# A two-layer hybrid decoder step on one core: attention heads as a row of 34 jobs, sample selection by a bitwise search, cache rows in quarter tiles beside gate products

**Trace summary.** One profiled execution on the slowest core, in us unless ns is written; L12 is line 12 of the kernel. 1 busy time (PEld: TensorE's weight loads), 2 busy tenths in 40 slices (PEclk: granted clock), 3 DMA queues, 4 the chain that ended last, 5 costly groups with the idle time before them and its releaser, 6 DMA issues.

```text
span 2577.0 us, 45632 instructions
## 1 busy us (share of the span) xinstructions
PE 2317.9 (90%) x17143; PEld 2129.0 (83%) x17159; DVE 1498.2 (58%) x2234; ACT 795.6 (31%) x1379; POOL 791.7 (31%) x384
## 2 busy tenths in 40 slices
PE   5988999998669999999998889999975899999996
PEld 4965988898339899999998489888953698999995
DVE  3759877779556632132585797777855566132145
ACT  2233343331111432232242443333221125222233
POOL 2410322224213423333542022222331242343440
PEclk9977999999879999999999699999997899999998
DMA  4420222225732312323343022222464232223230
GB/s 117 132 61 10 73 59 59 62 57 184 283 131 65 99 57 83 89 82 90 110 128 88 2 65 56 59 57 57 138 226 193 91 99 73 74 81 88 83 98 35
DMA packets 321366, 238.03 MB, mean 92 GB/s; under 512 B 9560, under 2 KB 309576, under 8 KB 313080
## 3 DMA queue, kind: packets, MB, share of 16 engines
q1 hardware_dynamic: 304424, 154.69, 21.6%
q0 software_dynamic: 12032, 77.07, 7.6%
q10 hardware_dynamic: 4816, 4.96, 0.6%
HBM read 231.73 MB, written 4.96 MB: 92 GB/s over the span
## 4 chain that ended last, share of the span: by engine, by line
PE 78%; DVE 11%; ACT 4%; issue 3%; DMA 2%; ACTq 1%; SPq 0%; DVEq 0%; POOL 0%; POOLq 0%
PE PS L504 54%; PE PS L489 8%; PE PS L797 3%; DVE BB L1690 2%; PE PB L714 2%; PE PS L623 2%; PE PB L738 2%; PE PB L810 1%; DVE SG L1690 1%; PE PS L854 1%; DVE SG L1725 1%; DVE SQ L1430 1%; DMA KVB<-in_cache_v_dram,IDXH 1%; DVE TKS L1575 1%; PE PB L726 1%
## 5 line engine op out<-in xcount | busy, mean ns | idle before, releaser
L395 POOL TENSOR_TENSOR WL<-ST,WH 128x1024 fp32r<-128x1024 f32 x290 | 704.8, 2431 | 1526.1 <-ACT WH L949 1526.0
L949 ACT CAST WH<-ST 128x1024 fp32r<-128x1024 f32 x290 | 303.7, 1047 | 1090.3 <-PE PS L504 943.9
L504 PE MATMUL PS<-AXh,WH 128*128 128x280 f32 x2688 | 575.6, 296 | 21.0 <-DVE AXl L1758 12.6
L504 PE MATMUL PS<-AXl,WH 128*128 128x280 f32 x2688 | 571.6, 294 | 0.0
L504 PE MATMUL PS<-AXh,WL 128*128 128x280 f32 x2688 | 566.4, 292 | 0.0
L504 PEld LDWEIGHTS PS<-AXh,WH 128*128 128x128 f32 x2688 | 432.0, 190 | 23.0 <-issue 21.6
L504 PEld LDWEIGHTS PS<-AXl,WH 128*128 128x128 f32 x2688 | 432.8, 191 | 0.0
L504 PEld LDWEIGHTS PS<-AXh,WL 128*128 128x128 f32 x2688 | 428.1, 190 | 0.0
L504 PE MATMUL PS<-AHh,WH 128*128 128x280 f32 x1152 | 242.0, 291 | 3.6 <-DVE AHl L1823 3.4
L504 PE MATMUL PS<-AHl,WH 128*128 128x280 f32 x1152 | 243.1, 292 | 0.0
L504 PE MATMUL PS<-AHh,WL 128*128 128x280 f32 x1152 | 241.0, 290 | 0.0
(11 more groups left out here) (249 smaller groups left out, 3459.1 us busy)
## 6 DMA issues: line engine op xcount, KB each, us to landing
ST<-in_w_in_dram SPq DMA_DIRECT2D x114, 512.0 KB, 3.8
ST<-in_w_up_dram SPq DMA_DIRECT2D x64, 512.0 KB, 4.1
ST<-in_w_down_dram SPq DMA_DIRECT2D x64, 512.0 KB, 3.8
ST<-in_w_conv_out_dram SPq DMA_DIRECT2D x16, 512.0 KB, 3.8
ST<-in_w_attn_out_dram SPq DMA_DIRECT2D x16, 512.0 KB, 3.8
ST<-in_w_o_dram SPq DMA_DIRECT2D x16, 512.0 KB, 3.8
NAT<-in_x_prompt_dram SPq DMA_DIRECT2D x4, 512.0 KB, 3.9
o_y_dram<-NAT ACTq DMA_DIRECT2D x4, 512.0 KB, 2.6
```

What stands on the lines that cost most here:

```text
L395: pool.tensor_tensor(WL[slot][:, :, :], ST[s][:, :, :], WH[slot][:, :, :].bitcast(F32), ALU.subtract).then_inc(lo_done[s], 1)
L504: mm = pe.matmul(out[:, h, 0:RH], x[:, k, :], y[:, k, RH * h:RH * h + RH], start=(k == 0 and y is hi and x is WH[slot]), stop=(k == KC - 1 ...
L949: act.copy(WH[slot][:, :, :], ST[s][:, :, :]).then_inc(hi_done[s], 1)
```

**Timings so far.**

- Median of 3 runs: 2580.15 us (2579.83 to 2580.17)
- Profiled execution, its own time: 2578.84 us
- Its span, first to last instruction: 2577.0 us
- Mean granted TensorE clock: 0.941
- TensorE busy (matmuls): 2317.9 us, 90%
- DVE, ACT, POOL busy: 1498.2, 795.6, 791.7 us
- DMA: 238.03 MB, 92 GB/s over the span

**Task.**

```python
q, k, v, qi, ki, wi, u, bg, ga, gb = _project(x, w_in, pos)      # u = cg * h
s = relu(einsum('bqhd,bld->bqhl', qi, ki) * IDX_DIM ** -0.5)     # lightning indexer, 8 heads of 64
scores = einsum('bqhl,bqh->bql', s, wi)
sel = top_k(where(keypos <= qpos, scores, -inf), topk)           # prompt 128, sample 256 of 2052 keys
attn = softmax(q . k[sel] * HEAD_DIM ** -0.5) @ v[sel]           # 8 heads of 128, 2 KV heads
cy = conv_w[0] * up[t] + conv_w[1] * up[t+1] + conv_w[2] * up[t+2]   # short convolution of u
mix = (sigmoid(ga) * (attn @ w_oa) + sigmoid(gb) * ((bg * cy) @ w_ob)) @ w_o
x = layernorm(ALPHA * x + mix)
x = layernorm(ALPHA * x + square(relu(x @ w_up)) @ w_down)
```

**Modification.** The stages outside the part from the head weights to AO keep their instructions. In it:

1. **Head weights of the sample scores.** The 32-row products go to four row groups of one bank (PB[32b:32b+32, 0]) instead of four halves of PS[0] and PS[1]. The scores stay there spread over 128 partitions: TKX, 128x544, in place of TKS, 32x2080, by one copy of ACT. GA waits for nothing of this.
2. **Jobs.** The loop over heads becomes a list of 34 jobs (head, row tile): 32 of 128 rows, and two in which the last 16 rows of four heads stand together as 64 rows. Logits alternate between two column offsets of PB, and those of job j+1 stand ahead of job j's transposes. The loops of TensorE, ACT and DVE over heads are written out.
3. **Gate products between.** 24 units (H, CG, BG) are cut into steps of six matmuls, 192 steps in all, three before a job's transposes and two or three behind them (FILL).
4. **Selection.** The rounds over TKS go. A threshold is searched bit by bit: 45 steps, in each of which DVE counts the scores under a candidate (TENSOR_SCALAR with an accumulated output, 128x544), TensorE adds the four partial counts (BLK, 128x128, times one column), and DVE reads the total and sets the next bit. Steps 1 to 32 find the value, the rest ties by key number (ZK). A job has one step, every third job two.
5. **GB** moves out of the heads: eight units stand behind CONV, the first whole, the others in 56 steps between the transposes, logits and values of the sample attention, all into PS[0]. ACT takes exp(-z)+1 to one buffer, GE, and DVE multiplies BB by its reciprocal; CONV's results are copied to BB by ACT.
6. **Cache rows** come in quarters: four tokens for each partition, two buffers of four sequences (512 KB per DMA), both on AHh/AHl. POOL's list interleaves 16 such gathers with the GB and AO differences.
7. **Copies.** ACT alone copies turned keys and turned weights. SG's eight reciprocals stand on DVE ahead of the sample attention. The split of the attention output stands before the last output is ready, and AO's first unit is made in halves, the first of which needs no sample column.

The parts of the diff that the text speaks of:

```diff
@@ tables
+JOBS = ([(0, 0), (0, 1), (0, 4), (0, 2), (0, 3)] + [(c, r) for c in (1, 2, 3) for r in range(4)]
+        + [(4, 0), (4, 4), (4, 1), (4, 2), (4, 3)] + [(c, r) for c in (5, 6, 7) for r in range(4)])
+ROWS = (P, P, P, P, GRP * 16)
+FILL = [(3, 3 if j % 3 < 2 and j < 33 else 2) for j in range(len(JOBS))]
+STEPS = 45
@@ TensorE, head weights and GA
-                for par in range(2):
-                    for jh in range(2):
-                        col = 512 * (2 * par + jh)
-                        for g in range(2):
-                            pe.matmul(PS[par][0:RS, jh, :], WIB[:, g, :], RELU_S[g][:, col:col + 512],
+                for g in range(2):
+                    for b in range(4):
+                        pe.matmul(PB[32 * b:32 * b + 32, 0, :], WIB[:, g, :], RELU_S[g][:, 512 * b:512 * b + 512],
...
-                pe.wait_ge(tks_past, l + 1)
@@ TensorE, heads
+                def p_values(j):
...
+                    pe.wait_ge(pp_e, jobs + j + 1)
+                    if j > 0:
+                        pe.wait_ge(op_e, jobs + j)
...
+                    if step[0] > 0:
+                        pe.wait_ge(ct_rd, l * STEPS + step[0])
...
+                def counts(j):
+                    if step[0] < STEPS:
+                        if j > 0:
+                            pe.wait_ge(op_e, jobs + j)
...
+                        pe.wait_ge(ct_in, l * STEPS + step[0] + 1)
+                        pe.matmul(PB[:, 3, 508:509], BLK[:, :], bs[:, 0:1], start=True, stop=True).then_inc(ct_mm, 1)
+                        step[0] += 1
...
+                p_logits(0)
+                for j in range(len(JOBS)):
+                    if j + 1 < len(JOBS):
+                        p_logits(j + 1)
+                    if j % 3 == 0:
+                        counts(j)
+                    gate_products(FILL[j][0])
+                    p_transposes(j)
+                    counts(j)
+                    gate_products(FILL[j][1])
+                    p_values(j)
@@ DVE, heads
+                def count(x, bound, op):
+                    apart(dve, started)
+                    dve.tensor_scalar(JK[:, :], x, bound, 0.0, op, ALU.add, accum_out=bs[:, 0:1]).then_inc(ct_in, 1)
...
+                        dve.tensor_scalar(bs[:, 3:4].bitcast(I32), total, bs[:, 5:6], 2.0 ** (32 - i), ALU.is_gt, ALU.mult
+                                          ).then_inc(ct_rd, 1)
...
+                            own.link(dve.scalar_tensor_tensor(cand, cand, 1 << (31 - i), rej, ALU.bitwise_or, ALU.bitwise_xor))
+                            count(TKX[:, :], bs[:, 2:3], ALU.is_lt)
...
+                for j in range(len(JOBS)):
+                    if j + 1 < len(JOBS):
+                        p_max(j + 1)
+                    if j % 3 == 0 and step <= STEPS:
+                        threshold(step)
+                        step += 1
+                    if j + 1 < len(JOBS):
+                        p_inv(j + 1)
+                    p_turned(j)
+                    if step <= STEPS:
+                        threshold(step)
+                        step += 1
+                    for u in gates_done(j):
+                        if u % 3 == 1:
+                            gate_c(u)
+                        if u % 3 == 2:
+                            gate_b(u)
@@ ACT, heads: in each job, behind exp and norm of job j+1
+                    for u in gates_done(j):
+                        gate_high(u)
+                        if u % 3 == 0:
+                            gate_h(u)
+                    p_out(j)
@@ TensorE, sample attention
+                    for q in range(8):
+                        for t in range(4 * q + 2, min(4 * q + 6, 32)):
+                            k_transposes(t)
+                            if g == 1 and q % 2 == 1 and t == 4 * q + 3:
+                                gb_products(1)
+                        gb_products(1)
+                        logits(q)
...
+                    gb_products((6, 4)[g])
+                    pt_transposes(0)
+                    pt_transposes(1)
+                    gb_products((2, 4)[g])
+                    values(0)
+                    gb_products(4)
+                    pt_transposes(2)
+                    values(1)
+                    if g == 0:
+                        gb_products(6)
+                    pt_transposes(3)
+                    values(2)
+                    if g == 0:
+                        gb_products(6)
@@ ACT, sample attention
+                def gb(u):
+                    s = u % 2
+                    high(s, use(s, phase_use(s, GB) + u // 2 + 1), s, l * SLOT_USES[s] + slot_use(GB) + u // 2 + 1)
...
+                    act.activation(halves(GE[:, :]), PS[0][:, :, 0:RH], ACT.Exp, scale=-1.0).then_inc(evac_done[s], 1)
```

909 lines of the change are left out of this document (507 added, 402 removed).

**Outcome.** Faster: a run takes 2.5% less time than it did.

The changed kernel takes **2514.14 us**, median of 4 runs (2513.81 to 2518.05), against 2579.99 for the kernel before beside it (4 runs, 2577.99 to 2580.17): ratio 0.9752, 95% interval 0.9738 to 0.9767. That is 65.9 us less, where 95 were forecast: the right side, inside the range, by two thirds of the size.

A forecast was written before the change was run, and what follows sets the result against it. TensorE's row of work plus its gaps was taken as the bound. Per layer -11.1 - 46 + 9.4 = -47.7 us, -95.4 for two, gave 2483.4, as a median 2485 us; range 2436 to 2544, chance 0.75.

The forecast's parts named there:

- Step 1: Head weights of the index scores: products in 1.9 us instead of 8.7, GA's 4.3 us wait gone; gain 11.1 a layer.
- Step 2: Heads as jobs, first logits to CONV: 222 us plus 20 of waits, 242 in all, a gain of 46 a layer.
- Without waits 222 us: Head stage per layer with no waits: gate units 148.8, row jobs 89.7, less 7.0 and 18.6, plus 9 for counts.
- "neighbour" term: Head stage: POOL's subtractions hold a quarter of DVE's counts, 14 us of DVE time, 5 us of it reaching TensorE.
- Step 3: Sample attention, end of CONV to AO: 136.4 us plus 18 of waits, 154, a loss of 9.4 a layer.
- unit borders: Sample attention: GB units sharing one bank pair wait for ACT, about 2, 3 and 4 us at three borders.
- Better: Rival: DVE never late, DMA always early; stages of 222 and 140 us, gain 82 a layer, 2416 us; chance 0.08.
- The neighbour: Rival: each of 24 subtractions holds what TensorE waits for; 2590 us in full, about half, 2538, likelier; 2520 to 2570: 0.08.
- Gathers behind their readers: Rival, sample attention: every chunk 3 us late, 16 x 3 a layer, 2581 us, no change; chance 0.04.
- Lockstep: Rival, head stage: TensorE waits for DVE twice per count; at 2.3 us a count, 2629 us; chance 0.05.
- Not what it says: Rival: sample stage has no room for the moved work; 195 us, gain 7 a layer, 2566; part of a 0.08.
- the signs named beforehand: Head stage near 242 us, sample stage near 154, TensorE busy over 85%, L676's successor under 2.5, counts 0.6 to 0.8.

The follow-up runs named there:

- g2_all: Changed kernel with double counting steps moved, POOL's subtraction and value chunks earlier, CSO's transposes waiting less, QT copied earlier, eighth GB cast later: 2462.3 us.
- Run C: Changed kernel with the eleven jobs of two counting steps chosen, none right behind a job with a convolution gate on DVE: 2498.7 us.
- f2_after: Changed kernel with POOL waiting for the convolution gate's taps on DVE ahead of every third gate unit's subtraction: 2513.6 us.
- g4_twice: Changed kernel with each count on TensorE issued twice, same result: 2522.4 us.
- g3_straight: Changed kernel with all eight GB units straight behind CONV in two banks, no gate products beside the cache rows: 2555.0 us.
- e3_two: Changed kernel with the convolution gate's small copies and first-tap products on DVE written as operations with two SBUF inputs: 2526.6 us.
- f4_copies: Changed kernel with every second turned tile from the 18th on copied by DVE instead of ACT in the sample attention: 2521.1 us.

**Why the prediction was right, and where it was not.**

**Step 1, right, its one price by luck.** 11.1 us forecast, 12.2 and 12.7 measured. The new form took 2.59 us, in layer 1 1.92, and 1.9 was forecast. But that came from L657 in the earlier trace rows, which I called the same form and which isn't: its products are 64*32, the new ones 128*32. L657's 16 products took 1.96 us at a clock of 0.50, the new 16 took 1.92 at 1.00 (2.59 at 0.72 in layer 0). For as many columns at the same clock they cost about twice as much, and the two differences cancelled. The mask search was over, as argued: DVE's last mask operation ends at 273.7 and at 1498.0, some 5 us ahead of the first logits. What these wait for is ACT, whose copies QT stand behind the last GA unit's exponential; g2_all puts them ahead of it, and the wait of 3.10 us is gone.

**Step 2, the work: right.** "Without waits 222 us": 219 and 218 at full speed (busy time times clock). The count's 0.2 us holds (0.19 for a doubled one, 0.27 with all that a search adds). DVE took 157 us for the 166 forecast.

**Step 2, the waits: right in sum, wrong in kind.** 20 us forecast, 19.7 and 20.1 measured. I put 14 on gates that make values late; 3.5 in layer 0 lie there (L817 for DVE). The largest, 2.63, 2.16 and 4.45 us, are counts asked of DVE at the very start of a job that follows a gate, and 3.08 more stand ahead of the transposes of CSO, which the sum didn't have. I had costed a gate ahead of the job's copy, not the count ahead of both. Run C moves them, and the gain follows. The "neighbour" term, 5 us, rested on a wrong likeness: the count isn't held at all. The 14 us of DVE time that I gave it exist (20.7 in layer 0), but on small copies, casts and the steps' two-input operations; f2_after shows that taking them off the gates wins nothing. That the waits add up to the forecast is luck.

**The step of the sum that failed in step 2: I priced a wait at its own length.** All 20 us of waits were added at face value and all work at the clock of before; for a lower clock behind the waits the sum had nothing. 250.64 - 219 - 19.7 leaves 12 us for it in layer 0, and 245.20 - 218 - 20.1 leaves 7 in layer 1. That is the miss of 8.6 us (and of 3.2 in layer 1), since the work was 3 to 4 us less than forecast. Run C shows it from the other side: the waits down by 3.6 and 4.0, the stage by 12.3 and 6.9, with the same work. What the runs don't give is a price for one wait. The four runs with untouched heads have the same waits within 0.7 us, and what is left for the clock is 9 to 12 us in layer 0 and 6 to 8 in layer 1; g4_twice has nearly the same waits and a clock of 0.98. What decides behind which wait the clock falls stays open. The Trainium skill (TensorE: Matmul & The Clock Gate, Part 1: The HAM clock gate) states that an idle TensorE falls to 1.2 GHz. The rows above agree in so far as every fall in this stage follows a wait, with 0.56 and 0.50 behind the two longest counts; but behind the wait of 1.79 us the clock stays at 1.00, and behind those of 1.43 and 1.59 it doesn't.

**Step 3, the busy time: right, the waits: undersized.** TensorE is busy 138.4 us (141.2 in layer 1) against 136.4; at full speed that is 130 against 127 in the rows that the forecast added up (twice 28.80 x 0.92 and 14.60 x 0.82, and 49.6). The term that was mis-sized is the waits, 30.8 against 18: weights behind the gathers 4.6 (forecast 2), unit borders 2.3 and 3.1 (together 9 forecast, so less), value chunks 7.2, of which 4.9 in the second group (forecast 8, for the last two chunks). Left out of the sum altogether were ACT's copies at two banks, some 7 us of small hand-overs, and key chunks, 4.7. I had written that copies were "0.9 us late per quarter once two do" and then called it counted; it wasn't. The forecast that the stage has room was right: g3_straight gives the cover as 18 to 21 us a layer.

**Rivals.** *Better* failed, since DVE was late. *The neighbour*: the time never came near 2538, and the mechanism doesn't touch the count. *Gathers behind their readers*: 11.9 and 9.3 us of waits in the two layers, not 48. *Lockstep*: the step took 1.5 us of DVE (my 1.2), and TensorE waited at 8 of 45 counts in layer 0. *Not what it says*: the stage grew by 24 and 21 us, not by 50. Of the signs named beforehand some did not come: the sample stage took 169 us, not about 154, and was busy 82 and 83% of it, not over 85, L676's successor took 2.59 us in layer 0, and no count took 2 to 3 us.

**What to carry to other kernels.**

Price the waits of TensorE by their length and by the clock behind them, and do it for the stage, not wait by wait: here some 20 us of waits left 12 us more for the clock in one layer and 7 in the other, and a single wait of 1.4 to 4.5 us brought a fall that cost 1.7 or 3.4 us or, at 1.8 us, none. An edit which takes the long ones out can thus win more than it takes off the waits. When small steps of another engine are threaded through a fixed order, look at what stands ahead of the first of them in its queue, not at the average load. And compare stages by busy time times clock before calling a busy time the price of an instruction.

**What the hardware showed unexpectedly.**

- Which DVE operations POOL's subtraction holds: those with two SBUF inputs, even of one column (0.16 becomes 1.29 us), and plain copies (128x2, 0.17 becomes up to 1.97 us), casts and TENSOR_SCALAR of 528 columns from SBUF to SBUF. Not held: TENSOR_SCALAR_CACHE_REDUCE over 544 columns (3 started inside a subtraction in layer 0), TENSOR_SCALAR and RECIPROCAL of one column (5 and 3), and all that read PSUM. The Trainium skill (SBUF — State Buffer, section SBUF: two separate sides) names two SBUF inputs and the two-port modes as what takes the shared pair. The rows with two SBUF inputs agree (1.29 us), and for them it would have foretold that e3_two could not work; in which mode the one-input operations ran no run here shows.
- An accumulated output makes TENSOR_SCALAR slower: the count takes 0.78 us for 128x544, float32 in and bf16 out, plus 0.08 for reading its total; the same form without it (L1888) takes 0.50. A plain TENSOR_SCALAR (L1848) was held and the count was not; whether that has to do with its speed no run shows.
- One pass less for a 128x128 product of one column is about 0.1 us less work, but saved no time that the runs can tell (2513.4 against 2514.1), and TensorE waited 2 us a layer more.
- Profiled executions and medians part by up to 8 us in these kernels (g4_twice: 2514.6 profiled, 2522.4 median; f4_copies: 2513.6 and 2521.1, with a clock of 0.951 and 0.947): gains of a few us need the medians.
